# A two-layer decoder trunk: expert loops, token table, last product and mixer ends rewritten

### What does this kernel compute?

```python
for l in range(2):
    h = rmsnorm(x, g_mix[l]); z = h @ w_in[l]                # 1024 x 2724
    y = concat(mla(z), dilated(z), forgetting(z), differential(z))
    x = x + y @ w_out[l]
    h = rmsnorm(x, g_ffn[l])
    if l == 0:
        x = x + (silu(h @ w_gate) * (h @ w_up)) @ w_down     # inner width 2816
    else:
        logits = h @ w_router                                # 8 experts
        top_val, top_idx = top_k(logits, 2)
        gates = sum(one_hot(top_idx, 8) * softmax(top_val)[..., None])
        for e in range(8):                                   # inner width 3584
            x = x + gates[:, e:e+1] * ((silu(h @ wg[e]) * (h @ wu[e])) @ wd[e])
out = rmsnorm(x, g_final)
```

### Which lines change?

The step list of both mixers now ends tile by tile (`C` transposes, `E` product and add, `N` norm transposes, `L` logits). In layer 1 the expert input is scaled by the norm and the gain once, row by row. The token table is written to DRAM by four indirect stores and read back; the first expert's tokens are selected by a matmul with a one-hot matrix instead of a gather. Expert loops on ScalarE, VectorE and TensorE are written out; buffers of tokens and activations are doubled, the last activation of an expert is turned in the middle of the down product before, and its split is moved between units. The last expert's output is spread over the tokens by a matmul and added to `x` in SBUF, instead of through DRAM.

```diff
-         "W0", "J8", "W1", "YB", "J9", "WB", "H0", "J10", "H1", "YC"]
+         "W0", "J8", "W1", "YB", "J9", "WB", "J10", "C0", "H0", "E0", "H1", "N0", "C1", "L0", "E1", "N1", "L1"]
-TURN_AT = 3 * EX_STEPS - 7
+TURN_AT = 8
+SPLIT_DOWN = 2
...
 @block.gpsimd
-                for t in range(TILES):
-                    pool.wait_ge(x_done, 2 * (2 * DEPTH - 2) + t + 1)
-                    pool.dma_start(xy_d[t * P:(t + 1) * P, :], x[:, t, :]).then_inc(xy_out, 16)
-                pool.dma_start(xy_d[SEQ:SEQ + P, :], x[:, 0, :]).then_inc(xy_out, 16)
+            def slot_table():
+                pool.wait_ge(slots_done, 1)
+                pool.wait_ge(empty_out, 16 * ROUNDS)
+                for n in range(2 * TILES):
+                    j, t = divmod(n, TILES)
+                    pool.indirect_dma_start(slots_d, bass.IndirectOffsetOnAxis(ap=slot_i[:, j, t:t + 1], axis=0),
+                                            facts[:, j, t, :], None).then_inc(slots_out, 16)
+                    pool.wait_ge(slots_out, 16 * (n + 1))
...
 @block.scalar
+            def norm_out(n, t):
+                act.wait_ge(x_done, 2 * (n - 1) + t + 1)
+                squares(n, t)
+                if n == 1:
+                    act.wait_ge(rstd_done, TILES * n + t + 1)
+                    act.activation(hn[:, t, :], x[:, t, :], ACT.Copy, scale=rstd[:, n, t:t + 1]).then_inc(hn_done, 1)
+                else:
+                    act.dma_start(xy_d[t * P:(t + 1) * P, :], x[:, t, :]).then_inc(xy_out, 16)
...
 @block.vector
-                with dve.Fori(first, first + EXPERTS) as i:
...
+                for i in range(first, last + 1):
+                    for c in range(1, EX_CHUNKS):
+                        now = dict((what, i * EX_STEPS + j) for what, j in after.get(c, ()) if what != "silu")
+                        if c == EX_CHUNKS - 1:
+                            expert_chunk(i, c, 0, 1)
+                            act_low(i * EX_STEPS + EX_STEPS - 1)
+                            expert_chunk(i, c, 1, 4)
+                            continue
+                        expert_chunk(i, c, 0, 3)
+                        if "act" in now:
+                            act_times(now["act"])
+                        expert_chunk(i, c, 3, 4)
...
+            def add_last():
+                dve.wait_ge(unit_done, EXPERTS * EX_UNITS + FF_UNITS)
+                dve.wait_ge(scattered, 16 * LAST_ITEM)
+                dve.tensor_scalar(ex_out[:, xcols(1)], ps[:, 3, :], gate_of(LAST_ITEM), None, ALU.mult).then_inc(eo_done, 1)
                 for t in range(TILES):
+                    dve.wait_ge(x_back[t], 16)
+                    for h in range(2):
+                        dve.wait_ge(back_ps, 2 * t + h + 1)
+                        ins = dve.tensor_tensor(x[:, t, xcols(h)], x[:, t, xcols(h)], ps[:, 4 * t + h, :], ALU.add)
+                    ins.then_inc(x_done, 1)
...
 @block.tensor
+            def first_tokens():
+                pe.wait_ge(hn_done, 2 * TILES)
+                pe.wait_ge(sel_done, TILES)
+                for c in range(KC):
+                    for t in range(TILES):
+                        ins = pe.matmul(xg_bank()[:, c, :], hn[:, t, c * P:(c + 1) * P], sel[:, t, :],
+                                        start=(t == 0), stop=(t == TILES - 1))
+                ins.then_inc(xg_ps, 1)
...
-                with pe.Fori(first, first + EXPERTS) as i:
...
+                for i in range(first, last + 1):
+                    pe.wait_ge(xgT_done, i + 1)
+                    for c, (kind, s) in enumerate(ff_order(EX_STEPS)):
+                        if c == TURN_AT and i < last:
+                            turn_tokens(i + 1)
+                        if kind == "d" and s == EX_STEPS - 2:
+                            down(i, s, range(0, SPLIT_DOWN))
+                            turn(i * EX_STEPS + EX_STEPS - 1)
+                            down(i, s, range(SPLIT_DOWN, 4))
...
+            def add_last():
+                pe.wait_ge(back_done, TILES)
+                pe.wait_ge(eo_done, 2 * EXPERTS)
                 for t in range(TILES):
+                    for h in range(2):
+                        pe.matmul(ps[:, 4 * t + h, :], sel[:, t, :], ex_out[:, xcols(h)],
+                                  start=True, stop=True).then_inc(back_ps, 1)
```

More of the change, by code:

```diff
@@ L567, in expert_items, with store @@
                     expert_chunk(last, EXPERTS - 1, c)
-                expert_chunk(last, 0, EX_CHUNKS)
+            def store(r):
+                for t in range(TILES):
+                    sp.wait_ge(out_ready, r * TILES + t + 1)
+                    sp.dma_start(out[0].rearrange("(t p) d -> p t d", p=P)[:, t, :], hn[:, t, :]).then_inc(stored, 16)
             expert_chunk(0, 0, 0)
@@ L573, in _ @@
             count = sp.value_load(most_i[0:1, 0:1], min_val=0, max_val=SEQ)
+            store(0)
+            sp.wait_ge(stored, 16 * TILES)
             for r in range(1, ROUNDS):
                 with sp.If(count > r * SLOTS):
+                    expert_chunk(r * EXPERTS - 1, 0, EX_CHUNKS)
                     expert_items(r * EXPERTS)
-            sp.wait_ge(x_final, 1)
-            for t in range(TILES):
[L579 to L584, removed]
+                    store(r)
+                    sp.wait_ge(stored, 16 * TILES * (r + 1))
         @block.gpsimd
@@ L659, in scatter @@
                                         ex_out, None, compute_op=ALU.add).then_inc(scattered, 16)
[L660 to L671, removed]
@@ L673, in _, with reload, second_round @@
-            link(pool.memset(half_neg[:, :], -0.5))
+                pool.wait_ge(scattered, 16 * (scatters_before(i) + 1))
+            def reload():
+                for t in range(TILES):
+                    pool.dma_start(x[:, t, :], xy_d[t * P:(t + 1) * P, :]).then_inc(x_back[t], 16)
+            def second_round(r):
+                pool.wait_ge(x_done, 2 * (2 * DEPTH))
+                for t in range(TILES):
+                    pool.dma_start(xy_d[t * P:(t + 1) * P, :], x[:, t, :]).then_inc(xy_again, 16)
+                pool.wait_ge(xy_again, 16 * TILES)
+                pool.wait_ge(stored, 16 * TILES)
+                first = r * EXPERTS
+                gather(first)
+                for i in range(first, first + EXPERTS):
+                    if i + 1 < first + EXPERTS:
+                        gather(i + 1)
+                    scatter(i)
+                reload()
+                norm(2 * DEPTH + r)
@@ L674, in _ @@
+            link(pool.memset(half_neg[:, :], -0.5))
+            pool.dma_start(g_row[:, :], w["g_ffn"][DEPTH - 1].partition_broadcast(P)).then_inc(grow_in, 16)
+            pool.wait_ge(empty_done, 1)
+            for r in range(ROUNDS):
+                pool.dma_start(slots_d.rearrange("(r p e) k -> r p (e k)", r=ROUNDS, p=P)[r],
+                               empty_i[:, :]).then_inc(empty_out, 16)
             for l in range(DEPTH):
@@ L677, in _ @@
             token_rows()
-            pool.wait_ge(logit_ps, 1)
-            pool.dma_start(g_fin, w["g_final"].partition_broadcast(P)).then_inc(gfin_in, 16)
+            slot_table()
             pool.wait_ge(hn_out, 16 * TILES)
-            pool.wait_ge(xy_out, 16 * (TILES + 1))
-            pool.sem_inc(eo_free, 1)
-            expert_items(0)
+            for i in range(LAST_ITEM):
+                gather(i + 1)
+                if i == 0:
+                    pool.wait_ge(xy_out, 16 * (TILES + 1))
+                scatter(i)
+            reload()
+            norm(2 * DEPTH)
             pool.wait_ge(count_done, 1)
@@ L687, in _ @@
                 with pool.If(count > r * SLOTS):
-                    expert_items(r * EXPERTS)
-            pool.sem_inc(x_final, 1)
-            norm(2 * DEPTH)
+                    second_round(r)
         @block.scalar
@@ L704, in squares, with norm_in @@
                 act.activation(hn[:, t, :], x[:, t, :], ACT.Square, accum_out=sumsq[:, n, t:t + 1]).then_inc(sq_done, 1)
-            def norm(n):
+            def norm_in(n):
                 for t in range(TILES):
@@ L714, in norm @@
                     squares(n, t)
[L715 to L728, removed]
+            def norm_out(n, t):
[6 more added lines that the diff above has]
+                    act.dma_start(xy_d[t * P:(t + 1) * P, :], x[:, t, :]).then_inc(xy_out, 16)
+                    if t == 0:
+                        act.dma_start(xy_d[SEQ:SEQ + P, :], x[:, 0, :]).then_inc(xy_out, 16)
             def mixer(l):
@@ L764, in pt_copy @@
                                        ACT.Copy).then_inc(pt_ev[l], 1)
-                norm(2 * l)
+                norm_in(2 * l)
                 if l == 0:
@@ L795, in mixer @@
                             exps(k)
+                        if k == NJ + 1:
+                            act.wait_ge(y_done[l], NJ)
+                            if l == 0:
+                                dense_chunk("g", 0)
+                            else:
```

(209 more changed lines are left out.)

445 lines of the change are left out of this document (175 added, 270 removed).

### Where does the old version spend its time?

The page is one execution under the profiler, slowest core; times in us unless marked ns, Lnnn a source line. Parts: engine busy times, 40 slices in busy tenths (PEclk is TensorE's granted clock), DMA queues, the critical chain, the costliest instruction groups (busy, mean ns, idle before and its releaser), DMA issues.

```text
span 1545.5 us, 19758 instructions
## 1 busy us (share of the span) xinstructions
PE 1460.7 (95%) x6909; PEld 1151.4 (74%) x6909; DVE 1136.6 (74%) x1228; ACT 979.0 (63%) x1176; POOL 64.3 (4%) x82
## 2 busy tenths in 40 slices
PE   7999899999999699999999999999999999999993
PEld 4555799995555488778878878878877877887883
DVE  3543554553543589989989989989989988998995
ACT  1422544441422278778788788788778878878874
POOL 0200000000200100000000000000000000000001
PEclk9999899999999699999999999999999999999997
DMA  9820644353620779999999999999999999999952
GB/s 323 305 81 29 218 172 156 126 191 126 218 76 34 272 272 375 366 327 393 366 338 396 373 332 393 377 321 396 391 340 373 390 367 326 392 373 338 394 223 69
DMA packets 188239, 437.69 MB, mean 283 GB/s; under 512 B 7678, under 2 KB 14372, under 8 KB 188196
## 3 DMA queue, kind: packets, MB, share of 16 engines
q1 hardware_dynamic: 184884, 425.06, 74.5%
q0 software_dynamic: 3312, 12.06, 3.0%
HBM read 429.24 MB, written 7.86 MB: 283 GB/s over the span
## 4 chain that ended last, share of the span: by engine, by line
PE 90%; DVE 3%; ACT 2%; DMA 2%; issue 2%; POOL 0%; SPq 0%; ACTq 0%; POOLq 0%; DVEq 0%
PE ps L1585 70%; PE ps L1386 10%; PE ps L1400 3%; PE ps L1688 1%; DVE split L1136 1%; PE ps L1455 1%; PE ps L1420 1%; ACT split L817 1%; DMA xy_rows<-x 1%; PE ps L1436 1%; PE ps L1658 1%; DMA ring<-in_w_in 0%; PE ps L1648 0%; DVE wideT L1087 0%; DMA xy_rows<-hn,rows_out 0%
## 5 line engine op out<-in xcount | busy, mean ns | idle before, releaser
L1136 DVE TENSOR_TENSOR split<-ring,split 128x1024 fp32r<-128x1024 f32 x742 | 893.6, 1223 | 186.7 <-ACT split L806 85.0
L817 ACT ACTIVATE split<-ring 128x1024 fp32r<-128x1024 f32 x676 | 712.1, 1060 | 190.2 <-PE ps L1585 190.1
L1585 PE MATMUL ps<-split,hTs 128*128 128x512 f32 x2688 | 630.9, 393 | 8.4 <-DVE split L1136 4.6
L1585 PEld LDWEIGHTS ps<-split,hTs 128*128 128x128 f32 x2688 | 501.5, 189 | 117.5 <-DVE split L1136 10.5
L1585 PE MATMUL ps<-split,acts 128*128 128x512 f32 x1608 | 378.9, 392 | 22.7 <-DVE acts L1136 22.7
L1585 PEld LDWEIGHTS ps<-split,acts 128*128 128x128 f32 x1608 | 302.9, 189 | 87.6 <-DVE split L1136 23.1
L1386 PE MATMUL ps<-ring,hT 128*128 128x512 f32 (+2 forms) x384 | 150.9, 550 | 1.5 <-DMA ring<-in_w_in 1.3
L1585 PE MATMUL ps<-hTs,split 128*128 128x256 f32 x1056 | 129.8, 286 | 2.2 <-DVE hTs L1136 2.2
L1585 PEld LDWEIGHTS ps<-hTs,split 128*128 128x128 f32 x1056 | 129.5, 195 | 2.9 <-DVE hTs L1136 2.6
L806 ACT ACTIVATE split<-ring 128x1024 fp32r<-128x1024 f32 x66 | 69.4, 1057 | 92.0 <-PE ps L1585 92.0
L1386 PEld LDWEIGHTS ps<-ring,hT 128*128 128x128 f32 x384 | 72.4, 192 | 69.5 <-issue 65.5
(11 more groups left out here) (184 smaller groups left out, 639.9 us busy)
## 6 DMA issues: line engine op xcount, KB each, us to landing
ring<-in_w_exp_gate SPq DMA_DIRECT2D x57, 2048.0 KB, 9.0
ring<-in_w_exp_up SPq DMA_DIRECT2D x56, 2048.0 KB, 9.5
ring<-in_w_exp_down SPq DMA_DIRECT2D x56, 2048.0 KB, 8.9
ring<-in_w_in SPq DMA_DIRECT2D x8, 2048.0 KB, 9.4
ring<-in_w_ffn_gate SPq DMA_DIRECT2D x5, 2048.0 KB, 7.8
ring<-in_w_ffn_up SPq DMA_DIRECT2D x5, 2048.0 KB, 9.3
ring<-in_w_ffn_down SPq DMA_DIRECT2D x5, 2048.0 KB, 7.5
ring<-in_w_out SPq DMA_DIRECT2D x4, 2048.0 KB, 11.9
```

The costliest lines, as they stand in the source:

```text
L817: act.activation(ex_unit(v)[0], ex_part(c, u), ACT.Copy).then_inc(hi_done, 1)
L1136: dve.tensor_tensor(dst, src, high.bitcast(F32), ALU.subtract).then_inc(signal, 1)
L1585: ins = pe.matmul(dst, a[ia], b[ib], start=(first and i == 0), stop=(last and i == 2))
```

### How long did it take before?

| | us |
|---|---|
| time, median of 3 | 1549.65 |
| profiled execution, own time | 1547.34 |
| its span | 1545.5 |
| TensorE (PE) busy | 1460.7 (95%) |
| VectorE (DVE) busy | 1136.6 (74%) |
| ScalarE (ACT) busy | 979.0 (63%) |
| last mixer product to first dense product, layer 0 | 155.38 to 167.32 |
| last mixer product to first expert product, layer 1 | 506.23 to 539.01 |
| end of expert 4's last-but-one product to that of expert 5 | 1146.26 to 1268.87 |
| last expert product to the span's end | 1524.27 to 1545.5 |

### What was expected?

The prediction took TensorE to set the pace in the expert stage, busy 119.72 of 123 us. Its terms, 24 + 14 + 4 + 10 = 52 us won, gave 1498 us, range 1487 to 1513.

### Did it help?

Run time went down by 3.6%.

The changed kernel takes 1496.45 us (median of four) against 1550.48 us (the kernel before, with a fourth execution added): the ratio is 0.9644, 95% interval 0.962 to 0.9667, so it is 3.6% faster. The profiled execution took 1497.29 us by its own time, with a span of 1495.5 us, against 1545.5 us before: 50.0 us to account for.

What follows compares the result with a forecast made beforehand.

Steps and rivals of the forecast that it cites:

- the expert stage: Eight experts: turning the last activation inside the product before and splitting it between units saves 3 us each, 24 us.
- routing: Last mixer product to first expert product, 33 us: x copy and fact matmuls leave, smaller work enters; 14 us won.
- the end of layer 0's mixer: Layer 0: doing norm tile by tile shortens 12 us there by about 4.
- the end of the kernel: Last scatter and x reload leave, four matmuls and adds enter, output gate shared by two engines: 10 us won of 21.
- no more can come from there: Expert stage: matmul work is untouched, so nothing beyond the 24 us was expected.
- the late weight splits: Expert stage: 4.6 us of TensorE waiting over the kernel, counted within the about 3.3 us left per expert.
- The way to a slower kernel: Written-out programs fetched at DMA share 1.00: 0.35 us lost per 168 weight chunks, 59 us, giving 1557 us; slower 0.04.
- the selecting matmuls: Routing: sixteen come in, estimated at 3.5 us, at the 0.22 us of a fact matmul.

### Why was the prediction right?

The time forecast, 1498 us, and its sign were right, and so was the mechanism of its largest term. That the sum of 52 us came out is luck, since its errors cancel: the expert stage, routing, the end of layer 0's mixer and the end of the kernel won 36.9, 11.6, -4.3 and 7.6 us where 24, 14, 4 and 10 had been counted, and the start came 2.2 us later, which was not counted.

**Main cause: an expert's last down product no longer waits for its split activations.** Before, TensorE stood 2.65 us there in each of eight experts. One part of the change was put alone into the kernel before: the last activation is transposed (turned) in the middle of the product before it and not after it, and its split into a high and a low part is moved ahead of three weight splits. That took the time from 1547.74 to 1521.03 us, half of the whole gain. The two halves are not worth the same: with only the split put back behind the weight splits the changed kernel took 1534.84 us instead of 1495.62, and the wait was 3.01 us; with only the turn put back it took 1509.43 us, and the wait was 1.46 us.

**The expert stage, counted as 24 us, measured 36.9 us: right mechanism, too small a size.** The prediction counted only the idle time between TensorE's records, 3 us an expert. That idle time did go: from 25.8 us to 0.06 us over the stage (21.2 us at the last down products and 4.6 us at late weight splits). But 11.2 us came from the busy time, which the prediction held fixed because the products are the same ("no more can come from there"). Records behind a wait are longer. In two experts of the kernel before the 24 products behind the wait took 7.1 us instead of 5.73, at a mean granted clock of 0.79, between TensorE's levels of 1.2 and 2.4 GHz; the first 72 expert products took 19.27 us at 0.86, and 16.79 us at 1.00 after. Most of the rest, about 6 us, is in the other experts, at a full clock: over one period TensorE was busy 119.29 us before and 118.60 us after, with 542 records in both, 0.7 us an expert. There 48 products behind a wait took 11.44 us, and 11.16 us without one; that products around a wait overlap their neighbours less is argued, not shown. The Trainium skill (TensorE: Matmul & The Clock Gate, "What's actually happening") says that the array's clock is throttled by default and that activity releases it; the trace agrees, with 0.79 behind the idle time and 1.00 over the expert period of the kernel after.

**Written-out loops were not in the sum; they are worth nothing or about 9 us.** The prediction put the late weight splits (4.6 us) down to the same step as the long wait. They are another's: with the early turn and moved split alone they stayed, seven waits of 4.6 us in all, and with the loops written out they went. The traces show why they were late: in the kernel before ScalarE loads an activation table, 1.28 us, at the start of each turn of its loop, right ahead of that weight split, and the written-out loops have no such load there. (That the load alone made the difference, and not also the loop's branch, was not tested.) With only the loops of the kernel before written out, the time was 1548.81 us, the same as before: the late weight split at the loop's end went, but a wait of 2.57 us stayed, and the products behind it took 7.35 us at a granted clock of 0.77. Added to the kernel with the early turn, they took the time from 1521.03 to 1512.15 us. The way to a slower kernel that the prediction named, fetching the longer programs under a full DMA load, did not come: the instruction queue moved 0.93 MB instead of 0.44, the DMA share was 0.99, and TensorE was busy 948.34 of 948.40 us.

**Routing, counted as 14 us, measured 11.6.** Behind the last mixer product 16.5 us were won (32.8 to 16.3 us), since the copy of `x` and the fact matmuls left the path, although the selecting matmuls, estimated at 3.5 us, took 5.77 us: the trace has 32 records of them, not sixteen, at a mean granted clock of 0.65. Ahead of it 4.9 us were lost, for the reason given next: with tile 1's last product moved ahead of tile 0's norm transposes it ended 144.9 us after the layer's first projection, not 149.7.

**Layer 0's mixer end, counted as 4 us won, lost 4.3: the step that failed.** The prediction let norm tile by tile shorten the 12 us between the last mixer product and the first dense product (155.38 to 167.32 us). But these ran from tile 0's last product; tile 1's product already ran under tile 0's norm and ended at 158.80 us, 8.5 us before the first dense product. In the changed kernel that gap is 8.2 us, so nothing was to be had there; and tile 1's last product came later, 151.1 us after the first projection instead of 146.5. The timeline of the changed kernel (start, us, what, idle time ahead) shows why:

```profile
156.55 1.04 PE L1468 MATMUL ps<-const,hn 128*128 128x128 f32 x8
...
158.58 1.29 DVE L1231 TENSOR_TENSOR hTs<-hT,hTs 128x512 fp32r<-128x512 f32 x2
158.58 0.41 PE L1658 MATMUL ps<-const,hn 128*128 128x128 f32 x2 [0.99 <-issue]
159.79 0.42 DVE L1202 COPY hT<-ps 128x256 f32<-128x256 f32 x1
...
160.26 5.40 PE L1510 MATMUL ps<-ring,hT 128*128 128x512 f32 x8 [1.27 <-DVE hT L1202]
```

Tile 0's norm transposes and splits stand ahead of tile 1's transposes and copy on both engines, TensorE is idle for 0.99 and 1.27 us, and the last product takes 5.40 us at a mean granted clock of 0.68. With tile 1's product placed ahead of tile 0's norm transposes the same records took 3.70 us at 1.00. The clock does not fall each time: with the turn put back, and this order and the two waits as they are, the last product took 3.70 us in layer 0 and 5.38 us in layer 1. With tile 1's product ahead, the first dense product came 128.5 us after the first 64 projection products, against 132.7 us in the changed kernel and 128.3 before: the late product was all that was lost, and tile-wise norm won nothing. In layer 1 the tile-wise order paid in part: with tile 1's product ahead, the first expert product came 3.2 us later, since tile 0's routing no longer ran under that product.

**The end, counted as 10 us, measured 7.6.** The scatter and the reload left the path, but the matmuls that spread the last output took 3.69 us as one block, and the last norm still follows them: from the last add or reload to the span's end it took 8.3 us, and 7.4 us before.

**The start, not counted, lost 2.2 us.** The changed kernel loads a gain row of 512 KB at the start, beside the first weights; with that load issued after layer 0's mixer instead, the first projection started at 12.39 us rather than 14.54.

### What carries over to other kernels?

Price a wait of TensorE by the whole period that it sits in: the idle time, the products behind it, and the clock granted to them. Two waits in a row hide each other's price, so a fix that measures nothing alone can be worth something behind another: here about 9 us. Where work goes tile by tile over several engines, look at what the early tile's steps push back on each of them: here they delayed the late tile's last product, which ends the stage.

### What did the runs show of the hardware that had not been expected?

The clock behind a wait depended on more than the wait: after 2.65 us it fell in two experts of eight in the kernel before, after 2.57 us with loops written out it fell in seven of eight (7.34 us for 24 products, against 5.78 in the first expert), after 3.01 us it fell in six of eight, and after 1.46 us it held in all eight (5.79 to 5.82 us). Why the first two differ was not settled.

The same products kept TensorE busy for less time once the waits were gone: 948.34 us over the expert stage instead of 959.50. And this kernel's ScalarE loop carried two activation table loads of 1.28 us in each turn, which the same steps written out do not have.
